# Sums of squares of the keys as two rounded products in the first attention of an encoder trunk

## What was changed

The keys' squares are now made first, by themselves, then copied into a rounded tile `sq_hi` (fp32r) by ACT, and DVE subtracts it from the squares into `sq_lo` (fp32r). PE sums both against a rounded copy of the ones into the same bank. The queries' squares follow on ACT as a second instruction, and their sum stays a plain fp32 product. PE waits for `sq_lo` before the first of the two products. Two setup semaphores are merged into one.

```diff
+        sq_hi = place("sq_hi", (P, S), F32R, c)
+        sq_lo = place("sq_lo", (P, S), F32R, c)
+        head_ones_r = place("head_ones_r", (P, P), F32R, c)
...
         def head_sums_pe(pe, l, t):
             x, (_, sq, _) = X[l], qk_of(l, t)
-            pe.wait_ge(x["head_sq"], t + 1)
+            if l == 0:
+                pe.wait_ge(x["k_sq_lo"], t + 1)
+            else:
+                pe.wait_ge(x["head_sq"], t + 1)
...
             if l == 0:
-                pe.matmul(ps[:, 2, :], head_ones, sq[:, 0:S], start=True, stop=True)
+                pe.matmul(ps[:, 2, :], head_ones_r[:], sq_hi[:], start=True, stop=False)
+                pe.matmul(ps[:, 2, :], head_ones_r[:], sq_lo[:], start=False, stop=True)
+                pe.wait_ge(x["head_sq"], 3 * t + 3)
                 mm = pe.matmul(ps[:, 3, 0:W], head_ones, sq[:, S:KQ], start=True, stop=True)
...
         def head_square_act(act, l, t):
             x, (qk, sq, _) = X[l], qk_of(l, t)
-            act.wait_ge(x["taken"], (2, 1)[l] * (t + 1))
+            if l == 0:
+                act.wait_ge(x["taken"], 2 * t + 1)
+                act.activation(sq[:, 0:S], qk[:, 0:S], ACT.Square).then_inc(x["head_sq"], 1)
+                act.wait_ge(x["head_sq"], 3 * t + 1)
+                if t > 0:
+                    act.wait_ge(x["head_summed"], t)
+                else:
+                    act.copy(head_ones_r[:], head_ones)
+                act.copy(sq_hi[:], sq[:, 0:S]).then_inc(x["head_sq"], 1)
+                act.wait_ge(x["taken"], 2 * t + 2)
+                act.activation(sq[:, S:KQ], qk[:, S:KQ], ACT.Square).then_inc(x["head_sq"], 1)
+                return
+            act.wait_ge(x["taken"], t + 1)
             act.activation(sq[:], qk[:], ACT.Square).then_inc(x["head_sq"], 1)
+
+        def key_square_low_dve(dve, t):
+            x = X[0]
+            dve.wait_ge(x["head_sq"], 3 * t + 2)
+            dve.tensor_tensor(sq_lo[:], sq_a[t % 2][:, 0:S], sq_hi[:].bitcast(F32), ALU.subtract
+                              ).then_inc(x["k_sq_lo"], 1)
...
             take_a_dve(dve, 0, 0)
             take_a_dve(dve, 0, 1)
+            key_square_low_dve(dve, 0)
...
             take_a_dve(dve, 1, 0)
             take_a_dve(dve, 1, 1)
+            key_square_low_dve(dve, 1)
...
                 if t + 1 < DT:
                     qk_low_dve(dve, t + 1)
+                if t + 2 < DT:
+                    key_square_low_dve(dve, t + 2)
                 split_lo(dve, chunks_ahead(t))
```

More of the change, by code:

```diff
@@ L320, in trunk @@
         o_sq = place("o_sq", (P, W), F32, c)
+        c[0] = -(-(c[0] - 64) // 128) * 128 + 64
+        sq_hi = place("sq_hi", (P, S), F32R, c)
+        sq_lo = place("sq_lo", (P, S), F32R, c)
+        head_ones_r = place("head_ones_r", (P, P), F32R, c)
         assert c[0] <= tail, (c[0], tail)
@@ L397, in trunk @@
         warm_set = sem("warm_set")
-        gains_scaled = sem("gains_scaled")
-        lam_step = sem("lam_step")
+        setup_step = sem("setup_step")
         lam_exp = sem("lam_exp")
@@ L468, in trunk @@
             if l == 0:
-                names += ["qk_hi_ready", "qk_lo_ready", "minus_ready", "o_sq_ready",
+                names += ["k_sq_lo", "qk_hi_ready", "qk_lo_ready", "minus_ready", "o_sq_ready",
                           "o_summed", "o_ln", "o_exp", "o_normed"]
@@ L923, in setup_dve @@
                 dve.tensor_scalar(head_gains[:, g:g + 1], head_gains[:, g:g + 1], fac, None,
-                                  ALU.mult).then_inc(gains_scaled, 1)
-            dve.wait_ge(gains_scaled, 5)
+                                  ALU.mult).then_inc(setup_step, 1)
+            dve.wait_ge(setup_step, 5)
             for i in range(2):
@@ L930, in setup_dve @@
                                          scale=1.0, scalar=0.0, op0=ALU.mult, op1=ALU.add,
-                                         accum_out=lam[:, i:i + 1]).then_inc(lam_step, 1)
+                                         accum_out=lam[:, i:i + 1]).then_inc(setup_step, 1)
         def lambda_dve(dve):
@@ L935, in lambda_dve @@
             dve.tensor_tensor(lam[:, 4:5], lam[:, 2:3], lam[:, 3:4], ALU.subtract
-                              ).then_inc(lam_step, 1)
-            dve.wait_ge(lam_step, 3)
+                              ).then_inc(setup_step, 1)
+            dve.wait_ge(setup_step, 8)
             dve.tensor_scalar(lam[:, 4:5], lam[:, 4:5], LAMBDA_INIT, None, ALU.add
-                              ).then_inc(lam_step, 1)
-            dve.wait_ge(lam_step, 4)
+                              ).then_inc(setup_step, 1)
+            dve.wait_ge(setup_step, 9)
         def ffn_out_pe(pe, f):
@@ L1523, in attention_a_act @@
             norm_act_end(act, 1)
-            act.wait_ge(lam_step, 2)
+            act.wait_ge(setup_step, 7)
             act.activation(lam[:, 2:4], lam[:, 0:2], ACT.Exp).then_inc(lam_exp, 1)
```

## What the kernel has to compute

```python
def rmsnorm(x, gain):
    x32 = x.astype(jnp.float32)
    y = x32 * lax.rsqrt(jnp.mean(x32 * x32, axis=-1, keepdims=True) + EPS)
    return (y * gain.astype(jnp.float32)).astype(x.dtype)

def diff_attention(h, w_qkv, w_o, q_gain, k_gain, lam_p, subln_gain, t5_table, layer_idx):
    ...
    qkv = h @ w_qkv
    q, k, v = jnp.split(qkv, 3, axis=-1)
    q = rmsnorm(q.reshape(B, S, HA, 2, DA), q_gain) * (DA ** -0.5)
    k = rmsnorm(k.reshape(B, S, HA, 2, DA), k_gain)
```

## Where the time went without the edit

| | before |
|---|---|
| median of 3 runs | 1043.46 us (1043.12 to 1043.69) |
| the profiled execution's own time | 1045.89 us |
| its span on the slowest core | 1044.1 us |
| PE busy | 1021.6 us (98%) |
| DVE busy | 506.4 us (49%) |
| ACT busy | 474.9 us (45%) |
| share of PE in the chain that ended last | 89% |
| keys' sums (L1280), 16 records in 8 heads | 408.5 to 509.5 us, median 592 ns |
| granted clock of PE, 430 to 510 us | 1.00 |

### One profiled run, no edit

The page is one execution under the profiler, slowest core; times in us unless marked ns, Lnnn a source line. Parts: engine busy times, 40 slices in busy tenths (PEclk is TensorE's granted clock), DMA queues, the critical chain, the costliest instruction groups (busy, mean ns, idle before and its releaser), DMA issues.

```text
span 1044.1 us, 14731 instructions; the slowest of 8 cores (1035.5 to 1044.1 us)
## 1 busy us (share of the span) xinstructions
PE 1021.6 (98%) x5682; PEld 843.9 (81%) x5682; DVE 506.4 (49%) x1027; ACT 474.9 (45%) x904; POOL 177.8 (17%) x89
## 2 busy tenths in 40 slices
PE   8999999999999999999999999999999999999996
PEld 6888888888888887888888999999999999365331
DVE  5622212222111122688847999665899865133001
ACT  5533223332233333477647766556876564134101
POOL 0544444444454334100000000000000000000000
PEclk9999999999999999999999999999999999999999
DMA  7533322322333342333436976577899679998997
GB/s 201 163 95 101 100 87 95 101 84 68 86 98 89 102 130 66 116 104 103 129 127 213 299 252 198 173 243 261 273 322 291 175 243 277 336 315 287 312 334 251
DMA packets 58901, 190.62 MB, mean 183 GB/s; under 512 B 6864, under 2 KB 7760, under 8 KB 58832
## 3 DMA queue, kind: packets, MB, share of 16 engines
q1 hardware_dynamic: 56320, 184.41, 56.4%
q10 hardware_dynamic: 2512, 5.28, 1.9%
HBM read 189.40 MB, written 0.26 MB: 182 GB/s over the span
## 4 chain that ended last, share of the span: by engine, by line
PE 89%; DMA 4%; DVE 2%; ACT 1%; issue 1%; POOL 1%; SPq 0%; ACTq 0%; DVEq 0%
PE ps L587 18%; PE ps L594 13%; PE ps L599 13%; PE ps L595 13%; PE ps L588 8%; PE ps L1880 7%; DMA w_raw<-in_w 3%; PE ps L1613 2%; PE ps L1626 2%; PE ps L1164 1%; PE ps L1006 1%; PE ps L1199 1%; PE ps L1201 1%; PE ps L1200 1%; PE ps L1368 1%; DMA gains_x<-in_x 1%
## 5 line engine op out<-in xcount | busy, mean ns | idle before, releaser
L517 ACT CAST w_hi<-w_raw 128x1024 fp32r<-128x1024 f32 (+1 forms) x242 | 223.9, 942 | 183.1 <-PE ps L599 172.6
L522 POOL TENSOR_TENSOR w_lo<-w_raw,w_hi 128x1024 fp32r<-128x1024 f32 (+2 forms) x81 | 176.3, 2185 | 249.8 <-ACT w_hi L517 249.8
L522 DVE TENSOR_TENSOR w_lo<-w_raw,w_hi 128x1024 fp32r<-128x1024 f32 (+2 forms) x161 | 171.6, 1086 | 7.7 <-ACT w_hi L517 7.5
L594 PE MATMUL ps<-x_hi,w_hi 128*128 128x512 f32 x416 | 165.3, 397 | 3.7 <-DVE x_lo L685 3.7
L595 PE MATMUL ps<-x_lo,w_hi 128*128 128x512 f32 x416 | 161.7, 389 | 0.0
L599 PE MATMUL ps<-x_hi,w_lo 128*128 128x512 f32 x416 | 161.5, 392 | 0.0
L587 PE MATMUL ps<-xw,w_hi 128*128 128x368 f32 x352 | 101.1, 363 | 2.6 <-DVE g_win L906 2.2
L587 PE MATMUL ps<-xw_g,w_hi 128*128 128x368 f32 x352 | 99.0, 358 | 0.1
L587 PE MATMUL ps<-act_w,w_hi 128*128 128x368 f32 x352 | 98.7, 358 | 0.0
L594 PEld LDWEIGHTS ps<-x_hi,w_hi 128*128 128x128 f32 x416 | 78.2, 188 | 20.6 <-ACT w_hi L542 3.0
L599 PEld LDWEIGHTS ps<-x_hi,w_lo 128*128 128x128 f32 x416 | 78.1, 188 | 18.0
(11 more groups left out here) (232 smaller groups left out, 1515.0 us busy)
## 6 DMA issues: line engine op xcount, KB each, us to landing
w_raw<-in_w SPq DMA_DIRECT2D x245, 512.0 KB, 6.0
w_raw<-in_w SPq DMA_DIRECT2D x48, 384.0 KB, 3.9
w_spare<-in_w SPq DMA_DIRECT2D x31, 512.0 KB, 17.7
w_raw<-in_w SPq DMA_DIRECT2D x48, 320.0 KB, 3.6
bias_a<-in_bias_a ACTq DMA_DIRECT2D x16, 192.0 KB, 2.7
w_once<-in_w SPq DMA_DIRECT2D x4, 512.0 KB, 7.3
gains_x<-in_x ACTq DMA_DIRECT2D x3, 512.0 KB, 13.0
w_raw<-in_w SPq DMA_DIRECT2D x4, 256.0 KB, 9.5
```

The costliest lines, as they stand in the source:

```text
L517: act.copy(w_buf[i][1][:, 0:size], w_buf[i][0][:, 0:size]).then_inc(hi_ready, 1)
L522: eng.tensor_tensor(w_buf[i][2][:, 0:size], w_buf[i][0][:, 0:size], w_buf[i][1][:, 0:size].bitcast(F32), ALU.subtract).then_inc(done, 1)
L594: pe.matmul(ps[:, bank, :], hi, x[0], start=first, stop=False)
```

## On the chip

The kernel needs nearly the same time, 0.22% more.

| | before | after |
|---|---|---|
| median, 7 runs of each on the same chip | 1043.69 us | 1046.63 us |
| ratio after to before, 95% interval | | 1.0022 (1.0013 to 1.0032) |
| the profiled execution's own time | 1045.89 us | 1046.47 us |
| its span on the slowest core | 1044.1 us | 1044.7 us |
| first transpose to first scores, mean of 8 cores | 22.94 us | 22.53 us |

What follows compares the result with a forecast made beforehand. The prediction held that PE is never free for long where the change acts. Six looped heads add 2.1 us, perhaps 0.1 more in the last; the first two give 1.3 back: about +0.9 us, 1044.4 us, range 1042.3 to 1046.8.

Steps and rivals of the forecast that it cites:

- The saving is covered by a wait: Head loop: PE does less work, but already waits 0.29 us for the squares, so scores begin about 0.35 us later each turn.
- The later start of the sum: Keys' squares in each turn: square 0.6 us, copy 0.62, remainder 0.68 plus handovers end near 483.35, 1.0 us after today's start.
- what PE saves per head: Keys' sum on PE: 1.12 to 1.13 us becomes two products of about 0.47 us, some 0.65 us less per head.
- The turn and the loop: Third to eighth head: each turn about 0.35 us later, +2.1 us over six heads.
- nothing in the loop swallows this: Head loop: rsqrt, exps, gains and squares follow from the head sums, so the later time goes round the loop.
- The last turn: Last head, where ACT is late with casts: perhaps 0.1 us more than in the other turns.
- The two heads ahead of the loop: First two heads: squares are ready early, so both give their 0.65 us, -1.3 us.
- The sum: Whole kernel: about +0.9 us, carried to the end by PE's chain, giving 1044.4 us.
- a change within 0.2%: Whole kernel: time stays within 0.2% of before, chance 0.64.
- The case that was called the strongest on the other side: Head loop: ACT, DVE and handovers lose 0.8 us a turn, +3.5 us, 1047.0 us; slower by over 0.2% had chance 0.24.

## Review

### Why the prediction was right in its mechanism and low in its size

**The cause.** The time rose because the keys' sum on the matrix engine waited in every turn of the head loop for a chain that had not been there: square, rounded copy, remainder. With the remainder's product put last and all else as in the change, the kernel took 1.0000 of the time before, against 1.0022 for the change. With the copy and the subtraction kept but nothing waiting for them and the old fp32 product, it took 1.0002. With the full wait kept and the old fp32 product back, it took 1.0052. So neither the extra work nor the rounded products made it slower, and the wait did. In each of the four middle turns of the loop PE stood idle for 0.93 to 0.96 us before the keys' sum.

**The saving is covered by a wait.** The prediction said that PE gets less work and still starts the scores later, since PE already waited 0.29 us for the squares in a turn. That held. The 0.29 us stood in the record of the weight load, and PE's own record showed no idle time there; but with the rounded products alone, without copy and remainder, a turn fell by 0.67 us, the 0.29 us and 0.38 us of cheaper products, and the time fell to 0.9961 of before. That is the gain which the chain took away.

**The later start of the sum.** The keys' sum was forecast to start 1.0 us later, from an ACT cast and a DVE subtraction of the same width, and came 0.94 us later: from the rsqrt's start to the keys' sum it was 11.95 us before (470.42 to 482.37) and is 12.89 us now (470.51 to 483.40). This term was sized well (its listed pieces add up to 483.39 us and not to the 483.35 us it gave, which changes nothing).

**The term that was mis-sized: what PE saves per head.** The prediction set 1.12 us, a piece of the chain that contains the start after a wait, against twice 0.24 us for a product in a running stream, and got 0.65 us. From the start of the keys' sum to the start of the queries' sum the fp32 product took 0.96 us and the rounded pair 0.57 us, so the saving was 0.39 us. The first rounded product needed 0.34 us to the next start, not 0.23, and was a piece of 0.50 us in the chain; the fp32 product had such a piece too, in its 1.12. In the second head, right behind rounded products and without a wait, the two figures are 0.85 and 0.47 us, again 0.38 us apart.

**The turn and the loop.** The turn was forecast 0.35 us longer and grew by 0.55 us (13.42 to 13.97): 0.94 less 0.39. The view that nothing in the loop swallows this held. The last turn grew by 0.82 us, not by 0.45. ACT comes late there and the whole new chain stands behind its casts: the sum starts 1.96 us after the square in place of 0.84, 1.12 us more, and the square itself 0.11 us later after the casts (2.77 us from the start of the weights' casts, 2.66 before), less the 0.39. In the other turns the keys' square, which does not wait for the queries, started 0.27 us sooner after the rsqrt than the common one had (10.84 us against 11.11), and here that help is missing. The first one grew by 0.25 us only (13.11 us before, 13.36 after): its scores began late, at 429.12, behind the new wait for the values, while ACT's rsqrt had begun at 428.87 (before the change 430.44, behind the scores' start at 430.33). Together 0.25 + 4 x 0.55 + 0.82 = 3.3 us, as measured from the first to the last scores on the mean of the cores (98.64 to 101.91 us); 2.1 or 2.2 us had been forecast.

**The two heads ahead of the loop.** They were to give back 1.3 us and gave 0.4 us. Each saved 0.38 to 0.40 us, and 0.36 us of the second head's share went into a wait for ACT, which scales the values in front of the first scores (0.77 us from the queries' sum to the scores, 0.41 before). The prediction had not looked at what else ends a wait there.

**The sum.** Forecast was +0.9 us, 1044.4 us, with a change within 0.2% as the likeliest case (0.64). Measured was 0.22% slower, just outside that case, with an interval of 0.13 to 0.32% that reaches into it (2.3 us by the ratio, 2.9 us between the medians, and 3.3 - 0.4 = 2.9 us by the trace up to the last scores). The median of 1046.63 us lies inside the range of 1042.3 to 1046.8 us, close to its upper end. The case that was called the strongest on the other side, 0.8 us a turn through other work of ACT and DVE falling into the added steps, is not what happened: the added steps ran as long as forecast, and the difference is PE's smaller saving, the last turn, and the wait for the values ahead of the loop.

### What to carry to other kernels

Before a product is split into cheaper ones, look at what its operand waits for: if the engine already waits for it, the instructions that make the split parts delay it, and in a loop they do so each turn (here 0.94 us a turn, for a saving of 0.39). Where the parts come at different times, give the matrix engine the early part and other work first and wait for the late part last; here that alone was worth 0.22%. Size a product's saving from start to start of the instructions around it, in the same place for both forms, and not from a chain piece behind a wait against a figure from a running stream.

### What the runs showed of the hardware that was not expected

One plain fp32 product of 512 columns cost a running PE only 0.85 us in the second head, against 0.47 us for two rounded ones, and in the loop, behind a wait, 0.96 against 0.57 us. The saving is nearly the same in both places (0.38 and 0.39 us). The extra 0.1 us is not the price of the wait, at least for the rounded pair: with the rounded products alone PE did not wait, and the same pair took 0.59 us from start to start (479.16 to 479.75). In the loop the sum stands behind the fp32 products of the weighted values, and in the second head behind rounded products; which difference costs the 0.1 us no run isolates. And 0.62 us of ACT and 0.68 us of DVE per turn, in a stage where both are busy for three quarters of the time or more (before the change 9.76 us of 13 us for ACT, 10.98 us for DVE), cost no measurable time as long as PE did not wait for their results (ratio 1.0002, 0.9992 to 1.0012).
